# Where the relative bias of the odd attention is added: VectorE in place, or TensorE in PSUM

### What does this kernel compute?

```python
s_loc = jnp.einsum('bqhd,brkhd->bhqrk', q_row, k_band).astype(jnp.float32)
bias = rpb32[:, row_bias_idx[None, :, None], col_bias_idx[:, None, :]]
s_loc = jnp.where(col_in[:, None, :], s_loc + bias[None], NEG_INF).reshape(b, h, GRID_W, n_loc)
s_ctx = jnp.einsum('bqhd,bchd->bhqc', q_row, k_ctx).astype(jnp.float32)
p = jax.nn.softmax(jnp.concatenate([s_loc, s_ctx], axis=-1), axis=-1).astype(v.dtype)
```

### Which lines change?

VectorE's addition of the bias tile in PSUM is dropped. TensorE leaves the accumulation of the scores open, waits until both bias tiles of the pair are masked, and accumulates, for each of the two heads, the product of the 128x128 float32 identity with the 128x256 bias tile onto the first 256 columns.

```diff
--- before.py
+++ after.py
@@ -1038,11 +1038,6 @@
                         h = 2 * (at % 4)
                         nm = neg_max[:, g % 2, h:h + 2]
                         dve.wait_ge(s["s"], at + 1)
-                        if not plan["even"]:
-                            dve.wait_ge(bias["pool"], 2 * at + 2)
-                            local = ps[:, 2 * (at % 2):2 * (at % 2) + 2, 0:SEQ]
-                            chain.add(dve.tensor_tensor(local, local, o_bias[:, 2 * (at % 2):2 * (at % 2) + 2, :], ALU.add))
-                            chain.wait()
                         ins = dve.tensor_reduce(nm, ps[:, 2 * (at % 2):2 * (at % 2) + 2, 0:n], AX_X, ALU.max, negate=True)
                         if has_sink(plan, g):
                             chain.add(ins)
@@ -1523,7 +1518,12 @@
                         else:
                             h += 8 * (g % 2)
                             rows = slice(DH * (h % 2), DH * (h % 2 + 1))
-                            ins = pe.matmul(out, o_q[rows, h // 2, t * P:(t + 1) * P], o_k[rows, h // 2, :], start=True, stop=True)
+                            ins = pe.matmul(out, o_q[rows, h // 2, t * P:(t + 1) * P], o_k[rows, h // 2, :], start=True, stop=False)
+                    if not plan["even"]:
+                        pe.wait_ge(bias["pool"], 2 * at + 2)
+                        for i in range(2):
+                            ins = pe.matmul(ps[:, 2 * (at % 2) + i, 0:SEQ], ident, o_bias[:, 2 * (at % 2) + i, :],
+                                            start=False, stop=True)
                     if masked:
                         c0 = (1 - t) * P
                         pe.wait_ge(st["vec"], 3)
```

### Where does the old version spend its time?

How to read it: one execution, slowest core, us unless ns; L and a number is a source line. 1 busy time by engine, 2 the same in 40 slices (tenths; PEclk the granted TensorE clock), 3 DMA queues, 4 the chain that set the end, 5 groups by cost and what they waited for, 6 DMA issues and landing times.

```text
span 1968.2 us, 25700 instructions
## 1 busy us (share of the span) xinstructions
PE 1831.9 (93%) x9236; PEld 1462.0 (74%) x9236; DVE 1340.0 (68%) x1132; ACT 1096.5 (56%) x1033; POOL 80.3 (4%) x115
## 2 busy tenths in 40 slices
PE   4999988999999999878599999999999999999994
PEld 2756567788788888656478888888888888888883
DVE  2566537554654462364478888889888888988884
ACT  3234535434534351244277777777777777777773
POOL 2010003100000000030100000000000000000000
PEclk8999999999999999989599999999999999999997
DMA  9355877955365543332289999999999999999992
GB/s 351 132 230 221 308 205 237 331 190 192 129 214 186 178 155 111 118 60 70 97 304 387 369 388 363 390 374 376 385 360 392 376 375 381 365 389 357 386 376 103
DMA packets 262080, 536.86 MB, mean 273 GB/s; under 512 B 34208, under 2 KB 79440, under 8 KB 262016
## 3 DMA queue, kind: packets, MB, share of 16 engines
q1 hardware_dynamic: 236144, 502.85, 70.8%
q0 software_dynamic: 8464, 28.96, 4.3%
q10 hardware_dynamic: 17408, 4.20, 1.1%
HBM read 512.34 MB, written 23.59 MB: 272 GB/s over the span
## 4 chain that ended last, share of the span: by engine, by line
PE 87%; DVE 5%; ACT 3%; issue 2%; DMA 2%; POOL 0%; SPq 0%; ACTq 0%; POOLq 0%; DVEq 0%
PE ps L1350 25%; PE ps L1352 25%; PE ps L1351 25%; PE ps L1542 2%; PE ps L1561 2%; PE ps L1368 2%; PE ps L1768 1%; PE ps L1521 1%; DMA raw<-in_e_w_mod 1%; DVE wlo L909 1%; ACT whi L633 1%; PE ps L1576 1%; DVE neg_max L1046 1%; DVE f_mod L962 1%; PE ps L1387 1%
## 5 line engine op out<-in xcount | busy, mean ns | idle before, releaser
L909 DVE TENSOR_TENSOR wlo<-raw,whi 128x2048 fp32r<-128x2048 f32 x428 | 979.1, 2292 | 320.3 <-ACT whi L633 319.7
L633 ACT ACTIVATE whi<-raw 128x2048 fp32r<-128x2048 f32 x428 | 819.3, 1917 | 390.9 <-PE ps L1352 385.1
L1350 PE MATMUL ps<-whi,hh 128*128 128x512 f32 x1504 | 596.1, 396 | 17.6 <-DVE hl L971 6.7
L1352 PE MATMUL ps<-wlo,hh 128*128 128x512 f32 x1504 | 589.5, 392 | 0.0
L1351 PE MATMUL ps<-whi,hl 128*128 128x512 f32 x1504 | 588.5, 391 | 0.0
L1350 PEld LDWEIGHTS ps<-whi,hh 128*128 128x128 f32 x1504 | 284.6, 189 | 76.5 <-issue 14.1
L1352 PEld LDWEIGHTS ps<-wlo,hh 128*128 128x128 f32 x1504 | 284.2, 189 | 60.2
L1351 PEld LDWEIGHTS ps<-whi,hl 128*128 128x128 f32 x1504 | 284.6, 189 | 57.0
L1350 PE MATMUL ps<-whi,m_hth 128*128 128x512 f32 x448 | 177.8, 397 | 1.9 <-DVE m_htl L1300 1.9
L1352 PE MATMUL ps<-wlo,m_hth 128*128 128x512 f32 x448 | 177.8, 397 | 0.0
L1351 PE MATMUL ps<-whi,m_htl 128*128 128x512 f32 x448 | 177.6, 397 | 0.0
(11 more groups left out here) (215 smaller groups left out, 1470.3 us busy)
## 6 DMA issues: line engine op xcount, KB each, us to landing
raw<-in_o_w_gate SPq DMA_DIRECT2D x224, 512.0 KB, 5.3
raw<-in_o_w_up SPq DMA_DIRECT2D x224, 512.0 KB, 5.7
raw<-in_o_w_down SPq DMA_DIRECT2D x224, 512.0 KB, 5.1
raw<-in_e_w_mod SPq DMA_DIRECT2D x48, 512.0 KB, 9.0
raw<-in_o_w_mod SPq DMA_DIRECT2D x48, 512.0 KB, 6.3
raw<-in_e_w_gate SPq DMA_DIRECT2D x44, 512.0 KB, 3.8
raw<-in_e_w_up SPq DMA_DIRECT2D x44, 512.0 KB, 4.7
raw<-in_e_w_down SPq DMA_DIRECT2D x44, 512.0 KB, 4.3
```

What stands on the lines that cost most here:

```text
L633: act.activation(whi[:, n % SPLIT, :], raw[:, s % RAW, :], ACT.Copy).then_inc(hi_ready, 1)
L909: dve.tensor_tensor(wlo[:, n % SPLIT, :], raw[:, s % RAW, :], whi[:, n % SPLIT, :].bitcast(F32), ALU.subtract).then_inc(lo_ready, 1)
L1350: pe.matmul(out, lh, rh, start=start, stop=False)
L1352: return pe.matmul(out, lh, rl, start=False, stop=stop)
```

### How long did it take before?

| | before |
|---|---|
| median of 3 runs | 1969.67 us |
| profiled execution, its own time | 1970.2 us |
| its span | 1968.2 us |
| TensorE matmul, busy | 1831.9 us (93%) |
| VectorE, busy | 1340.0 us (68%) |
| ScalarE, busy | 1096.5 us (56%) |
| GpSimd, busy | 80.3 us (4%) |
| granted clock of TensorE, mean | 0.971 |

### Faster or slower?

Change in run time: +0.58%.

The changed kernel took 1978.91 us, the median of 5 runs (1977.69 to 1984.62), beside 1969.49 us for the kernel before, the median of 5 runs on the same chip (1968.17 to 1971.56). The ratio is 1.0058, with a 95% interval of 1.0044 to 1.0072: slower by about 9 to 11 us, and clear of the noise.

The account below looks back on a forecast made before the run. The prediction took the serial odd attention as the path, with TensorE's in-order wait for masked bias delaying transposes: 2.9 us more for a group, less in the first and tail, 9 us over four groups, so 1978.7 us, range 1970.5 to 1986.

Parts of the forecast that it names:

- The stage is serial and its length arrives at the end: Odd layer's attention, about 80 us: everything later waits for it, so a change of its length should reach the end whole.
- The addition gives back up to 5.8 us: VectorE ahead of each maximum: some eight of 16 dropped additions, 0.72 us each with the gap, leave the path.
- The products cost 1.02 us for a pair: TensorE in the odd attention: two 256-column float32 products for each pair of heads, estimated 1.02 us, 16.4 us in all.
- loop over two pairs: Odd attention: load and mask 5.1, bias products 1.0, transposes 1.1, copy 0.7, maximum 1.25 us, together 9.2 us.
- Load and mask take 5.1 us from the first issue, and TensorE stands idle for some 1.45 us: Ahead of the transposes: TensorE waits 1.45 us for the masked bias, adds 1.02 us, starts transposes 2.5 us late.
- A cycle of four pairs grows from 18.44 to about 21.3 us: One group of the odd attention with its end work, followed through the queues: 2.9 us more than the old cycle.
- The first group loses less, with its first tiles loaded early: Start of the odd attention: early first bias tiles make the first group lose less than 2.9 us; no size given.
- Nine microseconds over four groups: Whole odd attention: four groups, with smaller losses in the first group and the tail, counted as 9 us slower.
- A TensorE with fewer pauses may drop its clock less often: TensorE in the odd attention: fewer pauses may mean fewer clock drops, which lessens the loss; no size given.
- The other side, 1963.9 us: Odd attention: masks come in time, products hide in TensorE's idle time, time falls by 5.8 us; chance of faster 0.06.

### Why was the prediction right, and where it was off?

The forecast was 1978.7 us, 9 us slower; the kernel took 1978.91 us, 9.4 us slower. The direction and the cause hold, and the size in the total; where in the stage the time falls doesn't, and the close total is in part luck.

**The main cause is that TensorE, which runs its products in order, waits for a bias tile that isn't masked yet, ahead of transposes that were ready.** With that wait alone, and no addition anywhere, the kernel took 1976.7 us, against 1963.9 us without it: 12.8 us. With the wait and the products both, it is 1978.9 us; with products of the same size on a tile of zeros and no wait, 1965.6 us. By the ratios to the kernel before, the four corners are 0.9963 (no addition), 0.9974 (products), 1.0035 (wait) and 1.0058 (both, the change). In per cent of the time before: dropping VectorE's addition -0.37, the wait +0.72, the products on top of it +0.23 (the intervals of 1.0035 and 1.0058 overlap, so this part is not clear of the noise), in all +0.58, that is 11 us by ratios, where the medians have 9.4.

The trace of the changed kernel has 15.1 us of idle TensorE until GpSimd is done, and the one before has none. This sum is not the price. In the whole stage TensorE was idle for 21.4 us before and 20.4 us after, so the new waits stand where other pauses went, while its busy time rose from 64.5 to 78.6 us. Read by itself, that would put the blame on the products; the kernels with only one of the two parts show that it is the wait. How the 12.8 us divide between late transposes and the half clock that follows a long wait is open.

Point by point:

- *The stage is serial and its length arrives at the end.* It holds, though not quite whole: in the profiled pair the stage grew by 13.1 us, and the part behind it shrank by 2.6 us (1059.4 to 1056.8).
- *The addition gives back up to 5.8 us.* With nothing added on any engine the kernel was 6.6 us faster: it holds, a little low.
- *The products cost 1.02 us for a pair.* At full clock they take 0.97 us from start to start (879.04 to 880.01 in the changed kernel's timeline). The float32 matmul needs four passes through the array by the Trainium skill, "FP8 and Floating Point Precision", section TensorE Precision Notes; an estimate from it, 512 columns four times at 2.4 GHz, is 0.85 us, and the measured 0.97 us decides. The forecast put one pair's products, 1.0 us, into each turn of its loop over two pairs, so some 8 us of them on the path. Behind the wait they added 2.2 us by the medians (1976.7 to 1978.9) and 4.5 us by the ratios, less than that. Without the wait they added 1.6 us in all by the medians, and TensorE's idle time in the stage fell from 16.8 us to 7.9 us. Behind a pause they were dearer: 1.87 us at half clock (838.73 to 840.60), and 1.60 us where the clock fell to half on the way (873.40 to 875.00).
- *Load and mask take 5.1 us from the first issue, and TensorE stands idle for some 1.45 us.* In the middle of the stage the changed kernel shows 5.25 us (868.09 to 873.34). TensorE's waits are of 0.45 to 3.99 us, 15.1 us in all, but they stand ahead of eight of the 16 pairs only. That the matrix products keep their order is also the rule of the Trainium skill, "TensorE: Matmul & The Clock Gate", section Step-by-step: what each phase is for: only weight loads are pulled ahead. The trace agrees: with the scores done at 871.25 and all that the transposes need done at 871.39, the transposes start at 875.00, behind the products.
- *A cycle of four pairs grows from 18.44 to about 21.3 us.* It grew to 21.70 us, near the forecast, which was worked out through the queues. The sum of added and removed busy time, 16.4 less 11.0 us, has the right sign by accident: the products alone added 1.6 us. The loop itself was forecast at 9.2 us for two pairs, at full clock; the turn with the 2.15 us wait took 10.7 us, from the exponentials at 868.08 to those at 878.81, with its transposes and part of its products at half clock.
- *The first group loses less, with its first tiles loaded early.* This step failed. In the profiled execution the first four pairs lost 5.7 us and the next cycle 4.7 us, more than the 3.3 and 1.5 us of the later ones. The tiles of pairs one and two are early, but those of the third are not: its loads start with the first exponentials at 832.11, and its products wait 3.99 us, until 838.73, and those of the fifth pair 3.21 us, until 851.05. Load and mask took 6.6 us both times, not the 5.1 us that the forecast took for every pair. Half clock follows, with products of 2.07 us and transposes of 1.91 us. Why these loads took longer was not tested; two loads of gate weights (512 KB each) were issued at 831.13, a microsecond ahead of the third pair's tiles, and one of the issues for the fifth pair took 2.08 us, where its neighbour took 0.58. In the rows, x4 of L1525 are the two products of a pair, and GpSimd's x4 are the masks of two pairs.

```profile
832.12 0.58 ACTq L663 DMA_DIRECT2D o_bias<-bias_scratch  x1
...
837.28 2.77 POOL L570 TENSOR_TENSOR o_bias<-o_bias,const 128x256 f32<-128x256 f32 x4 [47.09 <-DMA o_bias<-bias_scratch]
838.73 2.07 PE L1525 MATMUL ps<-o_bias,const 128*128 128x256 f32 x4 [3.99 <-POOL o_bias L570]
...
844.42 0.58 ACTq L663 DMA_DIRECT2D o_bias<-bias_scratch  x1
845.03 2.08 ACTq L663 DMA_DIRECT2D o_bias<-bias_scratch  x1
...
850.28 0.72 POOL L570 TENSOR_TENSOR o_bias<-o_bias,const 128x256 f32<-128x256 f32 x1 [0.56 <-DMA o_bias<-bias_scratch]
```

- *Nine microseconds over four groups.* The total was met in part by luck. In the profiled pair the four parts lost 5.7, 4.7, 3.3 and 1.5 us, 15.2 us in all, and 2.1 us came back at the head and the tail of the stage and 2.6 us behind it.
- *A TensorE with fewer pauses may drop its clock less often.* Hardly: the stage's mean granted clock was 0.88 before and 0.90 after, as TensorE still paused.
- *The other side, 1963.9 us, if the masks came in time and the products hid.* The change didn't do it, but two edits come near it: the products on zeros without a wait took 1965.6 us, and the changed kernel with its loads issued ahead of the exponentials took 1966.9 us, 3.5 us faster than before the change. The second edit also frees ScalarE's copy from standing behind the issue of the loads, and the kernel before was not run with it.

Moving the same wait and products behind the transposes brought the kernel back to 1969.5 us, level with the one before. So of the 15.0 us by which the change is slower than no addition at all (1978.9 and 1963.9 us), 9.4 us lie in what stands behind the wait in TensorE's queue. The other 5.6 us stayed: with that order VectorE's maximum waited for the products instead, 5.9 us in the trace.

### What carries over to other kernels?

Before work moves to another engine, ask what that engine must now wait for, and what ready work stands behind the wait in its order; then see whether the operand's arrival, not only the operation's length, fits the new place. Here the operand was early enough for VectorE's late addition and up to 4 us late for TensorE, which runs one pair ahead. Two cures helped here: to issue the producer as soon as its buffer is free (12.0 us), and to put the waiting work behind what is ready (9.4 us). The 16 additions of 0.7 us that the change took off VectorE were worth less than either, 6.6 us.

Idle time summed over waits for one engine, and busy time added, are not prices: they can trade places with other pauses. A kernel with only one of the two parts gives the price.

### What did the runs show of the hardware?

With more TensorE work the odd attention was shorter in the traces. With the bias added by no engine it took 81.4 us at a mean granted clock of 0.87. With two products a pair that wait for no bias it took 78.8 us at 1.00, on a tile of keys, and 80.0 us at 0.98, on zeros, although TensorE was busy for 70.4 and 72.1 us in place of 64.6. The rows are those of no addition and of zeros:

```profile
826.30:907.66 81.36, 64.55 (x528) 43.83 (x529) 40.12 (x49) 36.82 (x87) 20.19 (x28) 0.87 0.27 59
```

```profile
824.30:904.26 79.96, 72.10 (x592) 50.63 (x593) 39.98 (x49) 36.85 (x87) 20.21 (x28) 0.98 0.28 60
```

At the lower level, 1.2 GHz, eight transposes take 1.91 us, and at 2.4 GHz 1.04 us; in the changed kernel they ran at the lower one behind a wait of 2.15 us. The stage lengths are of single profiled executions, the one without products is the slowest of its five (1967.0 us, median 1963.9), and by the medians the products still cost 1.6 us. The higher clock shows in the other runs too: over the whole kernel it was 0.971 to 0.976 without products and 0.973 to 0.977 with products on zeros. That the clock is what offsets most of their cost was not tested by itself.
